# Banded attention: order of score, transposition and output-projection work on TensorE in the last three passes, and two weight splits placed elsewhere

### What does this kernel compute?

```python
def swa_mixer(x, w_in, b_in, sinks, w_o):        # 16 query heads, 2 key/value heads, head size 64
    proj = x @ w_in + b_in                       # (512, 1024) @ (1024, 1280)
    q, k, v = split(proj)
    # chunks of 64 tokens; a chunk sees its own and the previous chunk of keys (128 keys)
    s = einsum('bnqhgd,bnkhd->bnhgqk', q, kb) * (64 ** -0.5)
    s = where(valid, s, -inf)
    m = maximum(max(s, -1), sink)
    p = exp(s - m)
    p = p / (sum(p, -1) + exp(sink - m))
    o = einsum('bnhgqk,bnkhd->bnqhgd', p, vb)
    return o @ w_o                               # (512, 1024) @ (1024, 1024)
```

### What does the change do?

In passes 6, 7 and 8 TensorE now runs both halves of the scores of pair j and both transpositions of pair j-1 one after the other, and the filler steps only behind them. The filler of the output projection goes in half steps (one of the two 128-column blocks of a kb, three matmuls); it does kb 0 to 6 of column pair 0, then kb 7 with the products of the high part ahead of the wait for the low part, and column pair 1 only after that. Pass 6 has filler steps 1 (the last of the query projections) before the first value product, 2 half steps between the two, 3 behind; pass 7 has 1, 1 and 1; pass 8 has 2, 1 and then the rest. Before, full steps were used: pass 6 had 1 ahead of the scores, 1 between the value products and 2 behind; pass 7 had 1 ahead of the scores, 1 between the first half of the scores and the first transposition, and 1 behind; pass 8 had 1 and 1. On VectorE the split of W_o unit 1 moves from the end of pass 6 into pass 7, behind its second low part of probabilities and ahead of its normalisation, and the split of W_o unit 2 from the end of pass 7 to the place between the last two low parts of outputs. On ScalarE the split of W_o unit 2 moves from pass 7 to pass 8. The arithmetic is the same.

```diff
--- before.py
+++ after.py
@@ -646,16 +646,16 @@
                             mm.then_inc(unit_used, 1)
                         yield
 
-            def newest_output(n, m):
+            def newest_output(n, m, hi_ready, ready, count):
 
                 kb = KB - 1
                 slot, a = (n + len(WO_KBS) * m + 1) % SPLIT, WO_KBS[1].index(kb) * 256
                 o_hi, o_lo = wide(O_AT + kb * SEQ, O_AT + (kb + 1) * SEQ)
-                pe.wait_ge(o_hi_ready, PAIRS)
+                pe.wait_ge(hi_ready, count)
                 for c in range(2):
                     for part in w(slot, a + c * P, a + (c + 1) * P):
                         pe.matmul(bank[2 * m + c][:, :], part, o_hi, start=False, stop=False)
-                pe.wait_ge(o_ready, PAIRS)
+                pe.wait_ge(ready, count)
                 for c in range(2):
                     mm = pe.matmul(bank[2 * m + c][:, :], w_hi[:, slot, a + c * P:a + (c + 1) * P], o_lo,
                                    start=False, stop=True)
@@ -670,24 +670,19 @@
                         pe.wait_ge(expd, TB * HEADS)
                     next(pair_1 if half else pair_0)
                     yield
-                newest_output(n, 0)
+                newest_output(n, 0, o_hi_ready, o_ready, PAIRS)
                 for _ in pair_1:
                     pass
 
-            def first_out_pairs(n, order, free, ready, per_pair, scores_read):
-
-
-
-                pair_0, pair_1 = (out_pair(n, m, ready, per_pair) for m in range(2))
-                pe.wait_ge(*free)
-                for k, m in enumerate(order):
-                    if m and 1 not in order[:k]:
-                        pe.wait_ge(*scores_read)
-                    next(pair_1 if m else pair_0)
+            def window_out_pairs(n):
+
+                pair_0, pair_1 = (out_pair(n, m, w_o_ready, 2, by_half=True) for m in range(2))
+                pe.wait_ge(w_q_scaled, PAIRS)
+                for _ in range(2 * (KB - 1)):
+                    next(pair_0)
                     yield
-                next(pair_1)
-                for _ in pair_0:
-                    pass
+                newest_output(n, 0, w_o_hi_ready, w_o_ready, 2 * PAIRS)
+                pe.wait_ge(w_expd, CHUNKS * PAIRS)
                 for _ in pair_1:
                     pass
 
@@ -1022,8 +1017,7 @@
 
                         free_at = (w_q_scaled, j - 1) if j > 1 else (w_k_scaled, 1) if j else None
                         yield from project(n + j, j % 2, free_at)
-                    yield from first_out_pairs(n + PAIRS, [0] * 6 + [1, 0], (w_q_scaled, PAIRS), w_o_ready, 2,
-                                               (w_expd, CHUNKS * PAIRS))
+                    yield from window_out_pairs(n + PAIRS)
 
                 fill = fillers(n)
                 n += PAIRS + len(WO_KBS)
@@ -1037,41 +1031,55 @@
                 f(KB + 2)
 
 
-                for j in range(PAIRS + 1):
-
-
-                    before, after_0, after_1, between, end = {PAIRS - 2: (1, 0, 0, 1, 2), PAIRS - 1: (1, 1, 0, 0, 1),
-                                                              PAIRS: (0, 0, 1, 1, 0)}.get(j, (1, 0, 3, 2, 2))
-                    f(before)
-                    if j < PAIRS:
-                        if j == 0:
-                            pe.wait_ge(zeroed, 1)
-                        if j % GROUP_PAIRS == 0:
-                            pe.wait_ge(w_k_ready, j // GROUP_PAIRS + 1)
-                        if j == GROUP_PAIRS:
-                            pe.wait_ge(w_k_moved, 16)
-                        pe.wait_ge(*((w_q_moved, 16 * j) if j else (w_q_copied, 1)))
-                        pe.wait_ge(w_q_ready, j + 1)
-                        score(j, 0)
+                def q_in_place(j):
+
+                    if j % GROUP_PAIRS == 0:
+                        pe.wait_ge(w_k_ready, j // GROUP_PAIRS + 1)
+                    if j == GROUP_PAIRS:
+                        pe.wait_ge(w_k_moved, 16)
+                    pe.wait_ge(*((w_q_moved, 16 * j) if j else (w_q_copied, 1)))
+                    pe.wait_ge(w_q_ready, j + 1)
+
+                for j in range(PAIRS - 2):
+                    f(1)
+                    if j == 0:
+                        pe.wait_ge(zeroed, 1)
+                    q_in_place(j)
+                    score(j, 0)
                     if j == 0:
 
                         pe.wait_ge(w_v_biased, 1)
                         for t in range(TB):
                             mm = pe.transpose(bank[7][:, t * P:(t + 1) * P], sq[:, 0, t * P:(t + 1) * P], ident[:, :])
                         mm.then_inc(w_v_turned, 1)
-                    f(after_0)
                     if j:
                         turn(j - 1, 0)
-                    if j < PAIRS:
-                        score(j, 1)
-                    f(after_1)
+                    score(j, 1)
+                    f(3)
                     if j:
                         turn(j - 1, 1)
                         value(j - 1, 0)
-                    f(between)
+                    f(2)
                     if j:
                         value(j - 1, 1)
+                    f(2)
+                for j, after_turns, between, end in ((PAIRS - 2, 1, 2, 3), (PAIRS - 1, 1, 1, 1)):
+                    q_in_place(j)
+                    score(j, 0)
+                    turn(j - 1, 0)
+                    score(j, 1)
+                    turn(j - 1, 1)
+                    f(after_turns)
+                    value(j - 1, 0)
+                    f(between)
+                    value(j - 1, 1)
                     f(end)
+                turn(PAIRS - 1, 0)
+                turn(PAIRS - 1, 1)
+                f(2)
+                value(PAIRS - 1, 0)
+                f(1)
+                value(PAIRS - 1, 1)
                 mixer_out_stage(n - len(WO_KBS), nn + 1, fill, w_o_ready, 2)
 
             ffn(0, 0)
@@ -1487,7 +1495,7 @@
                         exps(1)
                         act.activation(esink[:, b, :], wmax[:, b, :], ACT.Exp, bias=sink[:, j:j + 1])\
                            .then_inc(w_esink_ready, 1)
-                    if j < PAIRS:
+                    if j < PAIRS - 1 or j == PAIRS:
                         step(n)
                         n += 1
                     if j:
@@ -1980,6 +1988,9 @@
                         o_lo(j - 2, 1)
                     if j:
                         pt_lo(1)
+                    if j == PAIRS - 1:
+                        step(n)
+                        n += 1
                     if j + 1 < PAIRS:
                         window_q_lo(j + 1)
                     if j < PAIRS:
@@ -1994,14 +2005,17 @@
                         part = wprob[b].rearrange("p (n k) -> p n k", k=P)
                         dve.tensor_tensor(part, part, wrsum[:, b, :].unsqueeze(2).to_broadcast([P, CHUNKS, P]),
                                           ALU.mult).then_inc(w_p_ready, 1)
+                    if j < PAIRS - 2:
                         step(n)
                         n += 1
                     if j == 0:
                         window_v_lo()
                     if j == 2:
                         window_k_lo(1)
-                for half in range(2):
-                    o_lo(PAIRS - 1, half)
+                o_lo(PAIRS - 1, 0)
+                step(n)
+                n += 1
+                o_lo(PAIRS - 1, 1)
                 out_stage(n - 1, nn + 1, WO_KBS, 1.0, UNIT, first_split=True)
 
             ffn(0, 0, False)
```

### What does the profiler show before the change?

One profiled execution on the slowest core, in us unless ns is written; L12 is line 12 of the kernel. 1 busy time (PEld: TensorE's weight loads), 2 busy tenths in 40 slices (PEclk: granted clock), 3 DMA queues, 4 the chain that ended last, 5 costly groups with the idle time before them and its releaser, 6 DMA issues.

```text
span 1871.8 us, 24055 instructions
## 1 busy us (share of the span) xinstructions
PE 1850.0 (99%) x8715; PEld 1524.2 (81%) x8715; DVE 927.0 (50%) x1337; ACT 695.9 (37%) x1149; POOL 24.5 (1%) x44
## 2 busy tenths in 40 slices
PE   9999999999999999999999999999999999999998
PEld 6888888877776888888888888888888788888888
DVE  5444444356887544444334444434378644444332
ACT  4323323245765423233333323323367433222332
POOL 1000000000000000000000000000000000000000
PEclk9999999999999999999999999999999999999999
DMA  5222223333332322322333322323322223222332
GB/s 168 91 101 92 95 84 110 113 101 102 91 91 62 102 95 96 101 90 87 106 111 102 101 96 94 95 86 108 123 79 80 79 90 101 93 97 90 94 104 85
DMA packets 59882, 181.85 MB, mean 97 GB/s; under 512 B 7472, under 2 KB 10032, under 8 KB 59824
## 3 DMA queue, kind: packets, MB, share of 16 engines
q1 hardware_dynamic: 59680, 181.05, 30.6%
q10 hardware_dynamic: 144, 0.03, 0.0%
HBM read 171.48 MB, written 2.10 MB: 93 GB/s over the span
## 4 chain that ended last, share of the span: by engine, by line
PE 95%; DVE 2%; ACT 2%; issue 1%; DMA 0%; POOL 0%; DVEq 0%; SPq 0%; POOLq 0%
PE bank L496 89%; PE bank L872 1%; PE bank L884 1%; PE bank L900 1%; ACT scratch L1452 0%; ACT wide_hi L1402 0%; PE bank L902 0%; DMA scratch<-x_dram 0%; PE bank L986 0%; DVE wide_lo L1964 0%; PE bank L522 0%; DVE wmax L1948 0%; DVE w_lo L1525 0%; PE bank L556 0%; DVE scratch L1995 0%
## 5 line engine op out<-in xcount | busy, mean ns | idle before, releaser
L1525 DVE TENSOR_TENSOR w_lo<-raw,w_hi 128x1024 fp32r<-128x1024 f32 (+1 forms) x343 | 392.3, 1144 | 816.0 <-ACT w_hi L1093 815.0
L1093 ACT ACTIVATE w_hi<-raw 128x1024 fp32r<-128x1024 f32 (+1 forms) x343 | 341.1, 995 | 845.5 <-PE bank L496 841.5
L496 PE MATMUL bank<-u_hi,w_hi 128*128 128x512 f32 (+1 forms) x1592 | 630.2, 396 | 0.3 <-DVE w_lo L1525 0.3
L496 PE MATMUL bank<-u_hi,w_lo 128*128 128x512 f32 (+1 forms) x1592 | 620.2, 390 | 0.0
L496 PE MATMUL bank<-u_lo,w_hi 128*128 128x512 f32 (+1 forms) x1592 | 620.1, 389 | 0.0
L496 PEld LDWEIGHTS bank<-u_hi,w_lo 128*128 128x128 f32 (+1 forms) x1592 | 298.0, 187 | 63.9
L496 PEld LDWEIGHTS bank<-u_hi,w_hi 128*128 128x128 f32 (+1 forms) x1592 | 298.6, 188 | 61.1 <-issue 1.1
L496 PEld LDWEIGHTS bank<-u_lo,w_hi 128*128 128x128 f32 (+1 forms) x1592 | 298.5, 188 | 59.2 <-issue 1.0
L496 PE MATMUL bank<-wide_hi,w_hi 128*128 128x512 f32 (+1 forms) x814 | 315.5, 388 | 2.0 <-DVE w_lo L1525 1.0
L496 PE MATMUL bank<-wide_hi,w_lo 128*128 128x512 f32 (+1 forms) x814 | 313.9, 386 | 0.0
L496 PE MATMUL bank<-wide_lo,w_hi 128*128 128x512 f32 (+1 forms) x814 | 313.9, 386 | 0.0
(11 more groups left out here) (208 smaller groups left out, 1252.3 us busy)
## 6 DMA issues: line engine op xcount, KB each, us to landing
raw<-ffn_in_dram SPq DMA_DIRECT2D x175, 512.0 KB, 3.2
raw<-ffn_out_dram SPq DMA_DIRECT2D x128, 384.0 KB, 3.0
raw<-mix_w_dram SPq DMA_DIRECT2D x51, 512.0 KB, 3.2
wide_hi<-wide_hi SPq DMA_DIRECT2D x28, 128.0 KB, 2.3
y_dram<-raw SPq DMA_DIRECT2D x8, 256.0 KB, 2.7
wide_lo<-wide_lo SPq DMA_DIRECT2D x14, 128.0 KB, 2.3
wide_hi<-wide_hi SPq DMA_DIRECT2D x7, 256.0 KB, 2.8
scratch<-x_dram SPq DMA_DIRECT2D x2, 512.0 KB, 8.5
```

The source lines that it names most:

```text
L496: mm = pe.matmul(out, a, b, start=first and k == 0, stop=last and k == n - 1)
L1093: act.activation(w_hi[:, slot, 0:cols], raw[:, (base + r) % RAW, 0:cols], ACT.Copy)\
L1525: dve.tensor_tensor(w_lo[:, s, 0:cols], raw[:, r, 0:cols], f32(w_hi[:, s, 0:cols]), ALU.subtract).then_inc(w_ready, 1)
```

### What were the times without the change?

| | before |
|---|---|
| median of 3 runs | 1875.03 us (1874.5 to 1876.14) |
| the profiled execution, its time | 1873.57 us |
| its span | 1871.8 us |
| TensorE (PE) busy | 1850.0 us, 99% |
| weight loads (PEld) busy | 1524.2 us, 81% |
| VectorE (DVE) busy | 927.0 us, 50% |
| ScalarE (ACT) busy | 695.9 us, 37% |
| mean granted TensorE clock | 0.998 |
| share of the chain that ended last, by engine | PE 95%, DVE 2%, ACT 2%, issue 1% |

### What happened to the run time?

The edit hardly moved the run time (-0.17%).

| | before | after |
|---|---|---|
| median, first comparison (11 runs each) | 1875.03 us (1871.89 to 1877.04) | 1871.1 us (1869.41 to 1874.22) |
| ratio, after to before, first comparison | | 0.9983, 95% interval 0.9976 to 0.9991 |
| median, second comparison (27 and 11 runs) | 1872.87 us (1871.41 to 1877.12) | 1873.34 us (1869.89 to 1874.79) |
| ratio, second comparison | | 0.9997, 95% interval 0.9988 to 1.0006 |
| span of the profiled execution | 1871.8 us | 1872.4 us |

The change is a small gain. The two comparisons give it different sizes, 0.17% and 0.03%; only the interval of the first excludes a ratio of 1. The means differ by 3.5 us in the first comparison and by 0.6 us in the second (there 38 executions of the kernel before, a copy of it included).

A forecast was written before the change was run, and what follows sets the result against it. The prediction took TensorE, busy 99% of the span, to bound the kernel, so only waits could be won. 2.4 us won less 1.2 given back made about 1.2 to 1.4 us, hence 1873.7 us, range 1871.8 to 1875.3.

The forecast's parts named there:

- TensorE bounds the stage, only waits can be won: Whole kernel: TensorE busy 99% of the span, products unchanged; waits around the last passes 3.9 us, perhaps 4.7 with refilling.
- Pass 6 wins nothing: Pass 6 keeps its 1.7 us of waits, as VectorE works there without a gap in an unchanged order.
- Pass 7 and the tail win about 2.4 us: Pass 7's 1.40 us wait shrinks to about 0.4; the 0.5 and 0.3 us waits go; some 2.4 us with refilling.
- Pass 8 gives back about 1.2 us: Last transpositions: TensorE gets there about 4.2 us earlier, the normalisation only 2.9 us, leaving a new wait of about 1.2.
- The time, 1873.7 us: Whole kernel: forecast time after about 1.2 to 1.4 us won, 0.07%; chance of staying within 0.2%: 0.89.
- A clock dip of the kernel before in its last passes: Rival from the follow-up reruns: stalls at 1437 to 1455 us lower its mean clock by 0.0005 to 0.001; no chance given.
- The strongest way to the other side: Last softmax: VectorE and ScalarE hand over later, the wait before the last transpositions grows to 4 us, kernel 1876.5 us.

### Why was the prediction right in the main and short on the time?

The main cause: TensorE lost less time waiting for VectorE in the last three passes of the banded attention, net 1.6 us. That is measured from start to start over one stretch, from the second value product of pass 6 to the last token sum behind the mixer (64.7 us before, 63.0 and 63.1 after, in two traces of each kernel). With the scores and transpositions of pass 7 earlier on TensorE, VectorE no longer waited 0.96 and 1.48 us for them. The prediction had 1.2 to 1.4 us and a time of 1873.7 us, between 1871.8 and 1875.3. The gain of the stretch repeats to 0.1 us; that of the timed medians doesn't.

- **TensorE bounds the stage, only waits can be won: right.** Its products are the same. The waits were 3.1, 0.5 and 0.3 us in the kernel before.
- **Pass 6 wins nothing: right.** From VectorE's normalisation ahead of it to its second value product both kernels take 7.69 us (1434.73 to 1442.42 and 1436.97 to 1444.66). The wait of 1.17 us became one of 0.51, with 0.39 us for the query transfer in its stead and the rest in small gaps; VectorE's order of work is the same there and it idles at most 0.3 us at a time, as foretold.
- **Pass 7 and the tail win about 2.4 us: a little small.** The wait of 1.40 us fell to 0.28, those of 0.52 us for the weight split and 0.30 us for the last output went. By distances from start to start, less those of matmuls that follow without a wait, the kernel before loses 1.56, 0.77, 0.47 and 0.37 us at these places and the changed one 0.45; 2.7 us were won. The term that was left out is the 0.37 us ahead of the first value product of pass 7, where the trace names no wait. The reason given, that VectorE starts the pass without its weight split of 1.22 us, is the smaller part: in the kernel before VectorE stood idle for TensorE behind that split (0.96 and 1.48 us), so TensorE's order held it up and not the split. With the split at its old place in the changed kernel the two waits for low parts in pass 7 were 0.35 and 0.65 us, not 1.40.
- **Pass 8 gives back about 1.2 us: right in size, and in part in its reason.** TensorE was to reach the last transpositions 4.2 us earlier and reached them 4.2 us earlier; the last normalisation was to come 2.9 us earlier and did; the new wait is 1.03 us, 1.19 from start to start. Within the 4.2 us, four half steps were put at about 2.8 us beside a figure of 0.76 us for three matmuls, which would make 3.0; the 0.76 us hold the refilling of the pipeline behind the small products, and three in mid-flow take 0.69 to 0.70 us. The reason given for the 2.9 us was that VectorE's weight split now stands ahead of the normalisation. One more VectorE operation of 1.14 us there made the wait 2.16 us, so VectorE is the last link; but by the trace the split holds the normalisation up by about 0.4 us only (an estimate), since ScalarE's exponentials end not much sooner, and with the split put back to the end of pass 6 a wait of 0.77 us stayed. The half steps that stand behind the transpositions cannot fill it. The Trainium skill (TensorE: Matmul & The Clock Gate, "Step-by-step: what each phase is for") says that matmuls stay in program order and that TensorE reorders only its weight loads. The trace agrees: the projection matmuls at 1456.39, whose weights and outputs were there, start behind the transposition at 1455.54.
- **Which part did it.** With VectorE's split of W_o unit 1 put back to the end of pass 6 the stretch was 0.7 us longer, and with the last block of column pair 0 not taking its high products first 0.5 us longer (one execution). The first leaves 0.9 us of the 1.6 for TensorE's new order, the last block's included, together with the move of the other split; what the order of scores and transpositions, the half steps and the order of the column pairs did each was not run apart. The prediction had put the move of the split and the order of the scores together and didn't tell them apart.
- **The time, 1873.7 us: above what was measured first.** The median was 1871.1 us, 3.9 us below that of the kernel before; the ratio of the comparison, 0.9983, makes it 3.2 us, at the low end of the range of 1871.8 us. The weak step is the one from the sum to the time: the median of either kernel moves by 2.2 us between the comparisons, more than the change wins. Measured again, the changed kernel had 1873.34 us and the kernel before 1872.87 us, a ratio of 0.9997 (0.9988 to 1.0006), with a copy of the kernel before at 0.9999 (0.9990 to 1.0008); that 1873.34 us is close to the forecast time is luck. Among the executions with a mean clock of 0.999 the second comparison has 1.3 us between the kernels, near the 1.6 us of the stretch. Part of the spread is the granted clock: of the changed kernel's 11 executions 7 had a mean of 0.999 in the first comparison and 4 in the second. Each fall that the traces show costs about 1.5 us. The profiled execution of the changed kernel had one in the forgetting attention, which the other three traces of the two kernels lack, and that of the kernel before had one at 6 to 12 us. Another part is not the clock: in the two traces without any fall the first token sum comes at 382.0 and 383.1 us. Why the kernel before was slower in the first comparison is not settled, as the clock of its executions was not recorded there.
- **A clock dip of the kernel before in its last passes, as a cause of the 3.2 us of the first comparison: not borne out.** Its waits of 1.40 us went by at clock 1.00 in both of its traces.
- **The strongest way to the other side was priced too low.** The prediction counted a last wait of 4 us, 2.8 us longer than its 1.2, as 2.8 us more time. With a wait of 2.16 us the stretch had already grown by 2.7 us, since the clock fell.

### What carries over to other kernels?

Where a filler covers the wait for another engine's chain, count what is left of it at the last link: half steps moved behind a blocked transposition shorten one wait and lengthen the next, and the net (here 2.7 less 1.2 us) is what counts. A vector operation that isn't urgent belongs where its engine waits for another one anyway (here 0.79 us for the exponentials ahead of the last normalisation), not in front of the row maxima that these exponentials wait for. Before an operation is blamed for a wait, see whether its engine stood idle behind it: there it held nothing up. A gain of 0.1% is read from the distance between two same instructions in the traces; the median of one and the same kernel moved by 0.12% from the first comparison to the second, for either kernel.

### What did the runs show of the hardware?

A wait of TensorE can cost about twice its length. After the wait of 2.16 us, with one VectorE operation added in pass 7, the granted clock was 0.50 for 2 us and 0.66 over the next 2 us, 1.7 us lost on top of the 1.1 us that the wait had grown. Without filler in the last passes 4.7 us of added waits became 10.5. After the 1.40 us wait of the kernel before the clock stayed at 1.00. The Trainium skill (TensorE: Matmul & The Clock Gate, "What's actually happening") says that the gate has just two levels, 1.2 and 2.4 GHz; the windows agree, with 0.50 and 1.00 and mixtures of them where a window holds a change.

Nor does the same wait always have the same effect. In the forgetting attention TensorE waits 2.06 us for ScalarE in all eight traces. In one of them, that of the changed kernel with VectorE's split put back, the clock fell there, and the matmul behind the wait took 0.79 us:

```profile
598.29 0.79 PE L657 MATMUL bank<-wide_hi,w_hi 128*128 128x512 f32 x1 [2.06 <-ACT wide_hi L1282]
```

In the changed kernel, behind the same wait, it did not, and the same matmul took 0.50 us:

```profile
600.92 0.50 PE L657 MATMUL bank<-wide_hi,w_hi 128*128 128x512 f32 x1 [2.06 <-ACT wide_hi L1282]
```

The fall at 586 to 590 us in the changed kernel came behind shorter waits, of 0.98 and 0.69 us, which the kernel before has at the same place at full clock. Executions with a mean clock of 0.998 took 1.8 to 2.9 us more than those with 0.999; that falls of this kind make up most of that is likely, and not shown for the executions without a trace.
